# The first x pieces on GpSimd's queue, and tile 2's statistics rows held to the end of tile 0

### What is the reference?

```python
h = rms_norm(x, norm_g[l])
z = h @ w_in[l]                                  # (B,S,IN_COLS)
xa, ga, q, f_pre, i_in, gb, gm = jnp.split(z, SPLITS, axis=-1)
# branch A
xa = causal_depthwise_conv(xa, conv_w[l], conv_b[l])
ya = rg_lru(xa, rg_wx[l], rg_bx[l], rg_wa[l], rg_ba[l], rg_lambda[l])
out_a = (ya * jax.nn.silu(ga)) @ proj_a[l]
# branch B
f = lb + (1.0 - lb) * jax.nn.sigmoid(f_pre)
o = hgrn2_chunked(heads(silu(q)), heads(1.0 - f), heads(i_in), heads(jnp.log(f)))
out_b = (rms_norm(o, hg_norm_g[l]) * jax.nn.silu(gb)) @ proj_b[l]
# merge
g_a, g_b = jnp.split(jax.nn.sigmoid(gm + b_merge[l]), 2, axis=-1)
x = x + (g_a * out_a + g_b * out_b) @ w_out[l]
return rms_norm(x, final_norm_g)
```

### What does the change do?

Pieces 1 and 3 of the first x go from ScalarE's queue to GpSimd's. The first weight load no longer waits for piece 0. The loads of tile 2's statistics rows wait for the last matmul group emitted before schedule time 4.0, the end of tile 0 (before, for nothing but their buffers). The scheduler's latency estimate of 8000 ns for x rows now holds for tiles 0 to 5 instead of 0 to 3.

```diff
+XLT = 6
+X2_AT = 4.0
...
         def x_load(tile, j, after=()):
             T, b, i = r_XR.take()
-            P.emit("sp", lambda e: e.dma_start(out=T[:, :], in_=xv[tile, j]), writes=[b], dma_sem=s_xr[i], cost=450.0, nbytes=1 << 19, after=after, lat=XLAT if tile < 4 else 2000.0)
+            P.emit("sp", lambda e: e.dma_start(out=T[:, :], in_=xv[tile, j]), writes=[b], dma_sem=s_xr[i], cost=450.0, nbytes=1 << 19, after=after, lat=XLAT if tile < XLT else 2000.0)
...
-                XF.append(P.emit(("sp", "act")[g % 2], lambda e, g=g, T=T: e.dma_start(out=T.rearrange("p (c t) -> p c t", c=2), in_=dram["xt"][0, :, 2 * g:2 * g + 2, :]),
+                XF.append(P.emit(("sp", "pool")[g % 2], lambda e, g=g, T=T: e.dma_start(out=T.rearrange("p (c t) -> p c t", c=2), in_=dram["xt"][0, :, 2 * g:2 * g + 2, :]),
                                  writes=b, dma_sem=s_xf[g], cost=450.0, nbytes=1 << 19, bias=FB))
...
         def ht_make(tile):
-            after = [P.chains["dense"]] if tile == 1 else ()
+            after = [P.chains["dense"]] if tile == 1 else live["hold2"] if tile == 2 else ()
...
-            hold = () if tile else XF[0:1] if not nload else groups[-LOOK:][:1] if len(groups) >= LOOK else ()
+            hold = () if tile else groups[-LOOK:][:1] if len(groups) >= LOOK else ()
...
+        at(X2_AT, lambda: live.update(hold2=[P.chains["dense"]]))
```

### What did one profiled run look like?

One profiled execution on the slowest core, in us unless ns is written; L12 is line 12 of the kernel. 1 busy time (PEld: TensorE's weight loads), 2 busy tenths in 40 slices (PEclk: granted clock), 3 DMA queues, 4 the chain that ended last, 5 costly groups with the idle time before them and its releaser, 6 DMA issues.

```text
span 1379.8 us, 25510 instructions; the slowest of 8 cores (1372.7 to 1380.0 us)
## 1 busy us (share of the span) xinstructions
PE 1332.3 (97%) x6966; PEld 643.4 (47%) x7106; DVE 1059.1 (77%) x1934; ACT 923.5 (67%) x1651; POOL 436.3 (32%) x757
## 2 busy tenths in 40 slices
PE   5998999999999999999999999999999999999997
PEld 2443444544445444454444444444444544444443
DVE  4676898787877877798767977778887787787465
ACT  4777878666777666777656776666767666667652
POOL 3534555444453433432223331113221213111120
PEclk9999999999999999999999999999999999999999
DMA  8999889999999999998999969696577776664361
GB/s 149 174 197 196 127 138 187 181 201 193 193 195 177 218 187 211 200 212 216 232 222 229 244 174 254 172 247 180 158 200 176 198 193 197 161 187 128 110 227 62
DMA packets 151274, 258.78 MB, mean 188 GB/s; under 512 B 44000, under 2 KB 44128, under 8 KB 150240
## 3 DMA queue, kind: packets, MB, share of 16 engines
q0 software_dynamic: 46368, 89.94, 42.8%
q1 hardware_dynamic: 74016, 158.81, 37.6%
q10 hardware_dynamic: 30752, 8.40, 3.7%
HBM read 301.91 MB, written 37.75 MB: 246 GB/s over the span
## 4 chain that ended last, share of the span: by engine, by line
PE 89%; DMA 5%; ACT 2%; issue 2%; DVE 1%; POOL 1%; ACTq 0%; SPq 0%; DVEq 0%; another core or an unknown queue 0%; POOLq 0%
PE PS L643 67%; PE PS L651 14%; DMA WR<-wpk 2%; DMA WS<-wpk 2%; PE PS L857 1%; PE PS L822 1%; PE PS L855 1%; PE PS L840 1%; PE PS L694 1%; PE PS L691 1%; DMA GA<-xt 1%; PE PS L815 1%; PE PS L875 1%; POOL WS L633 0%; PE PS L601 0%
## 5 line engine op out<-in xcount | busy, mean ns | idle before, releaser
L643 PE MATMUL PS<-HT,WS 128*128 128x512 bf16 x3496 | 820.9, 380 | 12.6 <-DMA WS<-wpk 2.8
L643 PEld LDWEIGHTS PS<-HT,WS 128*128 128x128 bf16 x3584 | 347.0, 98 | 400.4 <-issue 22.4
L633 POOL DMA_DIRECT2D WS<-wpk x305 | 167.7, 553 | 375.3 <-PE PS L643 236.5
L680 DVE SCALAR_TENSOR_TENSOR XC<-XA,PAR,XC 128x512 f32<-128x512 f32 x192 | 142.2, 743 | 1.6
L540 POOL TENSOR_SCALAR SMALL<-SMALL 128x4 f32<-128x4 f32 (+1 forms) x101 | 33.6, 333 | 314.4 <-DVE SMALL L862 226.9
L643 PE MATMUL PS<-SGB,WS 128*128 128x512 bf16 x498 | 116.1, 379 | 0.8
L541 POOL TENSOR_TENSOR SMALL<-SMALL,NHALF 128x4 f32<-128x4 f32 (+1 forms) x101 | 110.8, 1097 | 13.1 <-POOL SMALL L540 0.9
L643 PE MATMUL PS<-SG,WS 128*128 128x512 bf16 x497 | 113.0, 379 | 0.8
L845 ACT ACTIVATE SBF<-ST,G 128x128 bf16<-128x128 f32 x192 | 76.1, 396 | 23.9 <-DVE ST L849 19.9
L823 DVE TENSOR_TENSOR ATT<-PS,MSK 128x512 bf16<-128x512 f32 x64 | 43.1, 686 | 62.9 <-PE PS L822 58.0
L752 DVE TENSOR_TENSOR_SCAN BB<-KEEP,BB 128x512 f32<-128x512 bf16 x64 | 76.7, 1212 | 2.8 <-ACT BB L751 2.7
(11 more groups left out here) (143 smaller groups left out, 2273.7 us busy)
## 6 DMA issues: line engine op xcount, KB each, us to landing
WS<-wbf SPq DMA_DIRECT2D x335, 256.0 KB, 4.2
WS<-wpk POOLq DMA_DIRECT2D x305, 256.0 KB, 10.1
XR<-x SPq DMA_DIRECT2D x58, 512.0 KB, 9.3
wbf<-WS SPq DMA_DIRECT2D x80, 256.0 KB, 7.2
y<-XR SPq DMA_DIRECT2D x30, 512.0 KB, 5.5
HT<-xt POOLq DMA_DIRECT2D x7, 1024.0 KB, 12.7
WR<-wpk POOLq DMA_DIRECT2D x8, 256.0 KB, 21.3
HT<-x SPq DMA_DIRECT2D x2, 512.0 KB, 4.2
```

Source lines behind the costliest of these rows:

```text
L633: P.emit("pool", lambda e: e.dma_start(out=W.phys[:, :], in_=dram["wpk"][k]), [], [W], dma_sem=s_ws[1], cost=560.0, nbytes=1 << 19, after= ...
L643: P.emit("pe", lambda e, k=k: e.matmul(ps.f32, W.phys[:, k * 128:(k + 1) * 128], src(k), start=(k == 0), stop=(k == 7)), [W] + src_bufs(k) ...
L680: dve(lambda e, k=k: e.scalar_tensor_tensor(C[:, :], X[:, k:k + TT], par(P_CW + 8 * k + m), C[:, :], ALU.mult, ALU.add), [bX, bC, b_PAR], ...
```

### What were the times without the change?

| | |
|---|---|
| median of 3 runs (lowest to highest) | 1381.87 us (1378.45 to 1477.88) |
| the profiled execution | 1381.6 us |
| its span, slowest core (all cores) | 1380.0 us (1372.7 to 1380.0) |
| granted TensorE clock, mean by core | 0.996 to 0.998 |
| TensorE busy, page of core 0, span 1379.8 us | 1332.3 us, 97% |
| VectorE / ScalarE / GpSimd busy | 77% / 67% / 32% |
| DMA | 258.78 MB, mean 188 GB/s |
| chain that ended last, by engine | PE 89%, DMA 5%, ACT 2%, issue 2% |
| weight loads on GpSimd's queue (WS<-wpk) | 305, 256 KB each, 10.1 us from issue to landing |

### Faster or slower?

The edit hardly moved the run time (+0.43%).

| | before | after |
|---|---|---|
| median | 1381.0 us (13 runs) | 1387.02 us (13 runs) |
| ratio to before, 95% interval | | 1.0043 (1.0031 to 1.0054), 5.9 us slower |
| profiled execution | 1381.6 us | 1392.01 us |
| its spans by core | 1372.7 to 1380.0 us, mean 1376.4 | 1375.1 to 1390.5 us, mean 1381.5 |

Some executions of either kernel, in which the cores of one die run at a lower clock for long, are in the medians but not in the ratios.

A forecast was written before the change was run, and what follows sets the result against it. It took TensorE as the limit, fed in the first 140 us by a weight stream keeping the DMA engines busy. Gains of 1.5 us (start), 1.5 us (resident weights) and 2 us (ring) made 5 us: 1377 us, range 1370 to 1384.

The forecast's parts named there:

- the new latency estimate for the x rows of tiles 4 and 5: Tiles 4 and 5: the new latency only shuffles a queue with slack; no time was put on it.
- the gain itself: Whole kernel: 5 us less, from the first 140 us, where what is won reaches the end almost one for one.
- The start: First matmul, at 14.15 us before: SyncE's first x piece should land sooner, 1 to 2 us gained, 1.5 us in the sum.
- The waits for weights: TensorE's waits early in the kernel, 1.8 us and 2.5 us: they fall, worth 1.5 us and 2 us.
- resident weights: TensorE waits 1.8 us for them; weights issued earlier give a head start that takes away 1.5 us.
- the ring's: TensorE waits 2.5 us for these weights; the head start and tile 2's rows coming behind them save 2 us.
- Tile 2's held rows: 1.0 to 1.5 MB, issued at 98 to 112 us before, now come behind the ring's weights; part of that 2 us.
- The other side: Start: GpSimd's x pieces come 4 us late, competing with SyncE's; TensorE regains 2 us; 1384 us. No separate chance given.

### Why was the prediction wrong?

I predicted 1377 us, range 1370 to 1384; the kernel took 1387.02 us.

**The main cause, and the step that failed.** The prediction said that the new latency estimate for the x rows of tiles 4 and 5 only shuffles a queue with slack. It rewrote the order of tile 4, and in the new order TensorE reaches work whose data come late. With the estimate put back to tiles 0 to 3 alone the changed kernel took 1.0014 times the time before instead of 1.0043: about 4 of the 5.9 us. Put back for tile 5 alone it took 1.0022; alone in the kernel before, the estimate cost 8.0 us. The loss lies between 690 and 770 us, where TensorE was idle 4.3 us and lost 1.9 us of clock on the average core, and 0.12 us and nothing before.

**The second step that failed: the gain itself.** I forecast 5 us less and measured 5.9 us more, 10.9 us apart. The estimate explains 4.0 us of that. With it put back the kernel was still 1.9 us slower where I had it 5 us faster, so 6.9 us lie in the early parts. In the profiled execution about 4 of them are the gain of the first 200 us, 0.9 us instead of 5. A part of the rest lies in tile 4 again: with the estimate put back 2.3 us of idle and lost clock are left between 690 and 770 us, though the pieces alone leave 0.1 us there and the held rows alone 0.4 us; how the two together bring them is not shown.

**Why that order is bad.** In this stretch the DMA engines are full (busy share 1.0 to 1.1), and tile 4 is the first whose K and attention output are transposed by DMA. These transposes took up to 18 us to land before and up to 20 us after, while the scheduler reckons about 4 us (its 2000 ns for any DMA, 1500 ns more for these and the transfer). In the kernel before the consumers stood late enough in the order, and no core waited. In the new order they did not. The first matmul on a transposed K of tile 4 came 17.4 us behind the transpose's issue before and 11.3 to 11.5 us on the cores read after; on the slowest core this transpose now took 16.6 us. All eight cores waited 1.3 to 3.3 us for tile 5's statistics, which on the core followed hung on a transpose of 19.4 us through VectorE and GpSimd, and three cores 1.2 to 5.4 us for a transposed K. That the transposes are the root of this stretch's loss is supported by the run with them on TensorE in tile 4 and all of the change in place: 0.11 us of the 6.2 us were left, and the ratio fell to 1.0015 despite 3.5 us more matmul work. The order differs there too, and the ratio's interval (0.9986 to 1.0044) overlaps that of the changed kernel (1.0031 to 1.0054), so the profile carries this step more than the time does. Moving only the statistics matmuls later did not help (1.0078, all cores then wait for the next transposed K), nor did a longer estimate for the transposes (1.0053; the issue of one of them then holds ScalarE for 7 us).

The Trainium skill, "VectorE: DVE Perf Modes", section "Rules for kernel authors", advises for a 128x128 transpose to use TensorE if PSUM will do as destination and the DMA path otherwise. This case leans the same way for tile 4: with the old estimate and the rest of the change, the kernel took 0.9975 times the time before with tile 4's transposes on TensorE (interval 0.9942 to 1.0008) and 1.0014 with them by DMA (0.9999 to 1.0029), in two sets of runs whose intervals just meet.

**The start: wrong sign.** I took 1.5 us from the first matmul, because I expected the first piece to land sooner. It did, 5.7 us behind its issue instead of 9.5 us on average. But ScalarE and VectorE work in a fixed order, and in it the first piece of the other queue comes first. That piece reached ScalarE at 10.6 us with GpSimd's queue instead of 8.4 us with its own, and the first matmul came at 15.2 us on average instead of 13.7 us. So the piece that I expected to be faster was not the one that the start waited for. GpSimd issued its first piece 0.5 us later than ScalarE had (1.57 instead of 1.06 us), and the weights behind the two pieces start at 2.9 us and share the DMA engines with the x pieces; which of these made the piece late is not shown. The pieces on GpSimd's queue alone, with the weights not held, cost 4.3 us (1.0031). About 1.4 us of that is visible up to 692 us in the profile; the rest is not explained.

**The waits for weights: right, but worth less.** I took 3.5 us for them, from one core that had waited 1.8 us for resident weights and 2.5 us for the ring's. They went on every core, but the average core had waited only 1.0 and 1.8 us. In the balance of the first 200 us this, the later start and a clock loss of 1.8 us instead of 1.35 us leave a gain of 0.9 us on the average core.

**Tile 2's held rows: right.** I put their gain into the 2 us of the ring's waits. Held back alone, they made the kernel 3.2 us faster (0.9977, interval 0.9957 to 0.9998, so only just clear of no gain), and the ring's waits fell from 1.8 to 0.2 us on the average core. They are the one part of the diff that looks worth keeping by itself.

**The other side.** I named GpSimd's x pieces coming 4 us late, and 1384 us, as the strongest way to a loss. The piece that the start waits for did come late, by 2.2 us, and the pieces alone measured 4.3 us more, about 1385 us. That the largest loss would sit in tile 4 I did not see; what I had read of the trace lay in tiles 0 and 1.

### What carries over to other kernels?

In a program whose order comes from estimates, a changed estimate is a change of the whole order behind it: compare the two orders and look for the stretches where a consumer stands close behind a DMA that the scheduler thinks short. Shifting the consumer that waits only shows the next one; take away the late producer, or give it slack in the DMA traffic. When a load is moved to make data come sooner, look up which data the first consumer takes first: here one piece came 3.8 us sooner and the start 1.5 us later. Measure each part of a bundle alone: here the parts were worth +4.3, -3.2 and about +4 us (the estimate alone, in the kernel before, +8.0), and the bundle hid the one that pays.

### What did the runs show of the hardware?

- A DMA transpose of 128x512 bf16 within on-chip memory took 2.4 us from issue to landing at the quickest, for example between 1100 and 1200 us, where the DMA engines' busy share was 0.66. Where the share was 1.0 to 1.1 it took up to 17.9 us before, up to 20.1 us in the changed kernel and up to 26.5 us with the longer estimate for transposes. The Trainium skill, "VectorE: DVE Perf Modes", section "The three transpose paths", gives 1309 ns for a 128x128 block by DMA and 390 ns on TensorE. On TensorE the four blocks of one K took 0.39 us from start to end here, the next matmuls starting 0.23 us behind the first.
- The issue of a transpose on ScalarE's queue took 1.2 to 1.9 us in the kernel before, 3.5 us behind the one before it with two earlier ones under way. It took 6.8 to 8.3 us in the kernel whose scheduler reckoned longer transposes, 1.4 to 1.7 us behind the one before it with three under way. Distance alone does not set it: in the changed kernel, with two under way, it took 1.8 to 3.4 us at 1.7 to 1.8 us on four cores. During the long issues ScalarE started nothing else. I had counted DMA issues as free for the engine.
- Some waits on TensorE were followed by a granted clock below 1: 0.95 and 0.88 in the two windows of 10 us at a wait of 2.45 us, together 1.7 us, 0.7 times the wait itself. Others were not: in the kernel before with only the estimate changed, one core waited 3.55 and 0.48 us within 10 us and its clock stayed at 1.00. The Trainium skill, "Perfetto Trace Analysis", section "Matmul Optimizations", says that the engine scales its power with utilization and wants its matmuls back to back; the trace agrees where the clock fell, and that core shows that a wait of this length does not always bring it down.
